# Order of gate tiles, bonus operands, masks and block inverses in an FNet and RWKV-7 encoder on eight cores

## The chip, the cores and the metric

One Trainium2 chip, eight cores, each of which runs the same program on its own inputs, with no exchange between them. The metric is the device time in microseconds of the slowest core, as a median over runs.

## What is computed

A two-layer encoder over 1,024 tokens of 1,024 features, in float32. Layer 0 mixes by a Fourier transform, layer 1 by an RWKV-7 recurrence in both directions; each has a gated feed-forward behind it. The change lies in the mixer of layer 1, cut here to what matters:

```python
y = wkv7_scan(both(r), orient(decay), orient(k_dir), both(v), both(-kk), orient(b_dir))
# per step: state = state*w + (state@a) b^T + v k^T ;  y_t = state@r_t
y = y[0] + flip(y[1])
y = (y - mean) * rsqrt(var + GN_EPS) * ln_w + ln_b
bonus = sum(r * (k_dir[0] + k_dir[1]) * r_k, axis=-1) * v        # per head of 64
g = sigmoid(xg @ g1) @ g2
out = ((y + bonus) * g) @ w_o
```

## The kernel before

Each core owns 128 tokens (two chunks of 64). Layer 0 and the projections of keys and values are computed by all cores for all tokens. Then come, as blocks that end for all engines together, `states`, `recurrence`, `own_output` and `own_feed_forward`. Inside a block each engine has its own queue, written out by hand, and engines wait for one another on counting semaphores (`wait_ge`); `after` is a wait that is left out for counts of zero or less.

**states** brings the state of both directions up to the core's own tokens. It goes over 8 tiles of 128 features (`KT` = 8); `body(i, early, mid, late, linked)` runs for i from -2 to 8, and in one body tile i is finished (`late`), i + 1 prepared, and the chain of tile i - 1 linked. The chain is `link(t, n)` on TensorE (line 2294), n from 0 to 13: each link multiplies the running state by a chunk's operator, ScalarE's `carry` (lines 1771 and 1776) copies it out scaled, with a snapshot after each odd n, and the next link waits for that copy. Links stand between the other work of the tile by `one_link()`. In the last body (i = 8) only links are left, and `gate(tiles)`, the product sigmoid(xg g1) g2, in two calls: six tiles in front of one link, two in front of the last. The weights g2 are loaded by SyncE after the last merge (lines 1618 and 1619). `own_bonus` on TensorE (line 2370, eight tiles, and the edge product at 2374) comes after the last link. On VectorE the last body that has work is i = 7: additions Y1, Y2, Y3 (line 1992) and four `operator` steps (line 2002) of the last tile, then for the core's own tokens `own_bk` for both directions (line 2111, four operations each, keys times growth), `own_g` for both (lines 2117 to 2127, receptance and key operands), and `own_bonus` (from line 2133 the operands, from 2150 the products). GpSimd at last sends the last snapshot (line 1685), fetches the states before the core's tokens by two indirect DMAs (line 1732, into `first`), clears old semaphores and waits for `first` (line 1736).

**recurrence** does the core's two chunks for 16 pairs of heads and direction (`NP`). `gram` (2952) makes the products within a chunk, `triangles` on VectorE masks them (3102), 16 operations for each chunk. The 16x16 blocks on the diagonal are inverted by `substitute` (3110 and 3114, 30 short operations): SyncE's `exchange` sends the blocks to a scratch tensor in DRAM by eight DMAs (2864), takes them in with one block to a partition as `sub` (2868), writes back `inv` and its transpose `invt` (2871, 2873), and spreads them by eight DMAs each over `DI` and `DIt` (2882). There is one `sub`, one `inv`, one `DI`, one `DIt` and one `M`, for both chunks in turn. Then for each chunk `merge` (M from DI and F), and `advance`: X from the state, three solving products U1 to U3 with additions on VectorE (3123), the last product by DIt, its copy to `UV` on ScalarE (3070), the state product (3011), the outputs (3021, 3024) with their copy (3080). VectorE's queue is: copy of `first`, masks of chunk 0, half the masks of chunk 1, substitution 0, the other half, substitution 1, and then the additions of chunk 0 and chunk 1. TensorE's is: grams, turns, the question of the first states (3036), merge 0, advance 0, merge 1, advance 1.

## Time and profile before

| | us |
|---|---|
| median of 3 runs | 1959.23 |
| the 3 runs | 1949.12 to 1960.73 |
| the profiled execution | 1963.01 |
| span of its slowest core (core 1) | 1961.3 |
| spans of all cores | 1936.1 to 1961.3 |
| TensorE busy | 1693.0 (86%) |
| VectorE busy | 1023.1 (52%) |
| ScalarE busy | 647.5 (33%) |
| GpSimd busy | 392.0 (20%) |

Times in the rows count from the start of the span of core 1. TensorE is busy most of the time, but that is an average over stages: in the two that the change touches, from 1644 to 1784 us, the engines take turns. The line numbers are those of the kernel before.

### The profile page before, as it was taken

Reading aid. Unit: us, or ns where it says so; the run is one execution under the profiler, and the core shown is the slowest. Engines: PE = TensorE matmul, PEld = TensorE weight load, DVE = VectorE, ACT = ScalarE, POOL = GpSimd, SP = SyncE. Lnnn points to the kernel's source line nnn. Section 1 sums busy time; section 2 is a strip of 40 time slices with the busy share of each in tenths; the row PEclk is TensorE's granted clock in tenths of the full one; section 3 lists DMA queues with packets and bytes.
Section 4 is the critical chain, followed back from the end, with each engine's and each line's share of the span. In section 5 each row is a group of like instructions: output and inputs, shape, how many; then the busy total and the mean of one; then the engine's idle time right before and its main releaser. Section 6 shows DMA issues by size and latency. Waiting matters only on the chain. (4 is left out here: it accounts for less than half of the span.)

```text
span 1961.3 us, 30603 instructions; the slowest of 8 cores (1936.1 to 1961.3 us)
## 1 busy us (share of the span) xinstructions
PE 1693.0 (86%) x12913; PEld 1400.7 (71%) x12913; DVE 1023.1 (52%) x1577; ACT 647.5 (33%) x1053; POOL 392.0 (20%) x274
## 2 busy tenths in 40 slices
PE   2988999999999999998699894778888987556898
PEld 1776878888888888886478772567677776456897
DVE  6454343444435343536899813765555558634354
ACT  4223222221222121223366513334444454112243
POOL 2142224222422341220000135111111110300000
PEclk9897789999999999999799995677777787577899
DMA  6042112102210221033324144111111120115695
GB/s 193 22 130 60 42 39 65 52 14 65 64 43 22 64 65 43 22 87 76 118 44 107 38 133 134 41 29 30 34 35 35 35 50 20 48 24 181 178 299 163
DMA packets 207226, 144.49 MB, mean 74 GB/s; under 512 B 106367, under 2 KB 189439, under 8 KB 207090
## 3 DMA queue, kind: packets, MB, share of 16 engines
q1 hardware_dynamic: 201938, 125.36, 23.5%
q0 software_dynamic: 5152, 17.18, 3.0%
q8 instruction: 102, 1.67, 0.4%
q14 instruction: 34, 0.28, 0.1%
HBM read 123.05 MB, written 19.47 MB: 73 GB/s over the span
## 5 line engine op out<-in xcount | busy, mean ns | idle before, releaser
L109 PE MATMUL f_up<-l_x_hi,f_w_hi 128*128 128x512 f32 x704 | 285.5, 406 | 3.7 <-DVE f_t L902 3.7
L110 PE MATMUL f_up<-l_x_lo,f_w_hi 128*128 128x512 f32 x704 | 284.5, 404 | 0.0
L111 PE MATMUL f_up<-l_x_hi,f_w_lo 128*128 128x512 f32 x704 | 284.4, 404 | 0.0
L893 DVE TENSOR_TENSOR f_up<-f_up,everywhere 128x1024 f32<-128x1024 f32 x44 | 54.1, 1230 | 295.7 <-PE f_up L111 295.7
L109 PEld LDWEIGHTS f_up<-l_x_hi,f_w_hi 128*128 128x128 f32 x704 | 137.0, 195 | 36.4 <-issue 4.5
L110 PEld LDWEIGHTS f_up<-l_x_lo,f_w_hi 128*128 128x128 f32 x704 | 137.1, 195 | 32.2 <-issue 0.3
L111 PEld LDWEIGHTS f_up<-l_x_hi,f_w_lo 128*128 128x128 f32 x704 | 136.9, 194 | 32.3
L725 ACT ACTIVATE f_t<-f_up,l_taps 128x1024 f32<-128x1024 f32 x44 | 53.1, 1206 | 323.3 <-DVE f_up L893 323.3
L109 PE MATMUL f_dn<-f_a_hi,f_wo_hi 128*128 128x512 f32 x352 | 138.9, 395 | 9.2 <-DVE f_a_lo L952 6.8
L795 POOL TENSOR_TENSOR f_w_lo<-l_ff_w,f_w_hi 128x1024 fp32r<-128x1024 f32 x42 | 109.2, 2620 | 162.1 <-ACT f_w_hi L717 162.1
L110 PE MATMUL f_dn<-f_a_lo,f_wo_hi 128*128 128x512 f32 x352 | 138.3, 393 | 0.0
L111 PE MATMUL f_dn<-f_a_hi,f_wo_lo 128*128 128x512 f32 x352 | 138.1, 392 | 0.0
L916 DVE TENSOR_TENSOR everywhere<-f_dn,everywhere 128x512 f32<-128x512 f32 x176 | 114.7, 683 | 23.5 <-PE f_dn L111 22.7
L899 DVE SCALAR_TENSOR_TENSOR f_t<-f_up,l_taps,f_t 128x1023 f32<-128x1023 f32 x44 | 56.4, 1281 | 115.7 <-ACT f_t L725 114.8
L801 POOL TENSOR_TENSOR f_a_lo<-f_t,f_a_hi 128x1024 fp32r<-128x1024 f32 x20 | 47.7, 2403 | 325.3 <-ACT f_a_hi L735 325.3
L717 ACT CAST f_w_hi<-l_ff_w 128x1024 fp32r<-128x1024 f32 x42 | 43.9, 1050 | 154.1 <-DMA l_ff_w<-ffn_in 153.9
L1771 ACT ACTIVATE st_SV<-st_pc,st_onward 64x64 f32<-64x64 f32 x208 | 63.9, 307 | 76.8 <-PE st_pc L2294 73.9
L2294 PE MATMUL st_pc<-st_SV,st_ops 128*64 128x64 f32 x448 | 45.2, 290 | 46.0 <-ACT st_SV L1771 23.4
L109 PEld LDWEIGHTS f_dn<-f_a_hi,f_wo_hi 128*128 128x128 f32 x352 | 67.0, 190 | 25.1 <-DVE f_a_lo L952 7.2
L111 PEld LDWEIGHTS f_dn<-f_a_hi,f_wo_lo 128*128 128x128 f32 x352 | 66.9, 190 | 14.1
L110 PEld LDWEIGHTS f_dn<-f_a_lo,f_wo_hi 128*128 128x128 f32 x352 | 67.0, 190 | 14.0
L2294 PEld LDWEIGHTS st_pc<-st_SV,st_ops 128*64 128x64 f32 x448 | 28.2, 169 | 61.9 <-ACT st_SV L1771 26.5
(559 smaller groups left out, 3555.1 us busy)
## 6 DMA issues: line engine op xcount, KB each, us to landing
l_ff_w<-ffn_in SPq DMA_DIRECT2D x44, 512.0 KB, 6.4
everywhere<-ffn_in SPq DMA_DIRECT2D x16, 1024.0 KB, 14.9
f_wo<-ffn_out SPq DMA_DIRECT2D x11, 1024.0 KB, 5.0
l_ff_wo<-ffn_out SPq DMA_DIRECT2D x11, 1024.0 KB, 15.7
l_ff_w<-ffn_in SPq DMA_DIRECT2D x6, 1024.0 KB, 13.8
l_mix_w<-w_rkv SPq DMA_DIRECT2D x10, 512.0 KB, 3.8
fn_x<-fnet_fold SPq DMA_DIRECT2D x8, 512.0 KB, 6.0
fn_xr<-x_feat SPq DMA_DIRECT2D x8, 512.0 KB, 4.6
```

The costliest lines, as they stand in the source:

```text
L109: pe.matmul(out, whi, xhi, start=first, stop=False)
L110: pe.matmul(out, whi, xlo, start=False, stop=False)
L111: return pe.matmul(out, wlo, xhi, start=False, stop=last)
L717: act.copy(w_hi[u][i][:, :, :], w[i][:, :, :]).then_inc(s_whi, 1)
L725: act.activation(t[u][i][:, :].rearrange("p (a b) -> p a b", a=2), up[i][:, :, :], ACT.Identity, bias=c[:, bass.ds(k, 1), 3], scale=c[:, b ...
L795: pool.tensor_tensor(w_lo[u][i][:, :, :], w[i][:, :, :], f32(w_hi[u][i][:, :, :]), ALU.subtract).then_inc(s_wlo, 1)
L801: pool.tensor_tensor(a_lo[u][:, :], t[u][1][:, :], f32(a_hi[u][:, :]), ALU.subtract).then_inc(s_alo, 1)
L893: dve.tensor_tensor(flat, flat, rstd[:, :], ALU.mult).then_inc(s_scl, 1)
L899: dve.scalar_tensor_tensor(t[u][i][:, 1:S], flat[:, 0:S - 1], c[:, bass.ds(k, 1), 0], t[u][i][:, 1:S], ALU.mult, ALU.add).then_inc(s_conv, 1)
L916: dve.tensor_tensor(h[:, n, cc], dn[g % 4][:, :], h[:, n, cc], ALU.add).then_inc(s_add, 1)
L1771: act.activation(SV[q][half[hh], n + 1, hh, :], pc[half[hh], :], ACT.Copy, scale=onward[half[hh], t, n:n + 1]).then_inc(s["carry"], 1)
L2294: mm = pe.matmul(pc[half[hh], :], ops[q][:, n, hh, :], SV[q][:, n, hh, :], start=True, stop=True)
```

## The change

In `states`: the last body on TensorE has one link and one gate tile in turn, tile n - 1 behind link n for n from 1 to 8, and the bonus behind link 11, into banks of its own so that it waits for none of VectorE's products. On VectorE the four `own_bk` operations of direction 0 go between the last additions, and the bonus operands (now `own_edges`) ahead of `own_g`. GpSimd leaves the block without waiting for `first`; `s_first` is handed to `recurrence`, whose three readers wait for it.

In `recurrence`: VectorE masks both chunks before the first substitution and does both substitutions one after the other. `sub`, `inv`, `DI`, `DIt` and the scratch tensors exist twice; M of chunk 1 takes the place of DI of chunk 0, `invt` that of `sub`, U3 that of U1. The sends are halved between SyncE and ScalarE. SyncE writes back and spreads in the order: inverse 0, DI 0, inverse 1, DIt 0, DI 1, DIt 1. The last product waits for DIt on its own. Merge 0 stands ahead of the loop, merge 1 ahead of chunk 0's state product. The copy to `UV` is shared by ScalarE (lower half) and VectorE (upper half).

```diff
+        def bonus_bank(u):
+            tiles = PARTS[u]
+            bank = pm[:, 1, :, :].rearrange("p c t -> p (c t)") if u == 2 else pa[:, u, :]
+            return tiles, bank[:, 0:size(tiles) * WIN].rearrange("p (k t) -> p k t", t=WIN)
...
                 old_sems.clear(pool)
-                pool.wait_ge(s_first, 16 * NZ)
...
-                def own_bk(z):
+                def own_bk(z, some=range(4)):
...
+                    some(i == KT - 1, own_bk, 0, (0,))
                     some(mid, substitute, i + 1, range(8, 10))
                     for g in range(2):
                         some(late, add, "Y2", Y2, i, g)
                         some(mid, substitute, i + 1, range(10 + g, 11 + g))
+                    some(i == KT - 1, own_bk, 0, (1,))
                     for g in range(2):
                         some(late, add, "Y3", Y3, i, g)
                         some(mid, substitute, i + 1, range(12 + g, 13 + g))
+                    some(i == KT - 1, own_bk, 0, (2,))
                     some(late, operator, i, 0)
+                    some(i == KT - 1, own_bk, 0, (3,))
...
-                        for z in range(NZ):
-                            own_bk(z)
+                        own_bk(1)
+                        own_edges()
                         for z in range(NZ):
                             own_g(z)
                         own_bonus()
...
+                    if i == KT:
+                        for n in range(NPOS):
+                            one_link()
+                            if 1 <= n <= KT:
+                                gate(n - 1)
+                            if n == NPOS - 3:
+                                own_bonus()
+                        return
...
+        def send_half(eng, n, hh):
+            eng.wait_ge(s["tri"], 16 * n + 16)
+            for k in range(NB):
+                p0 = HD * hh + 16 * k
+                eng.dma_start(scr["blocks"][n, hh, k].rearrange("j s t -> s j t"),
+                              LR[n][p0:p0 + 16, :, 0, 16 * k:16 * k + 16]).then_inc(s[f"wr{n}"], 16)
...
                 for n in range(NCH):
-                    exchange(n, n % 2)
+                    send_half(sp, n, 0)
+                    take_in(n)
+                sp.wait_ge(s["mem"], MEM_DONE)
+                put_back(0)
+                spread(0, DI, "inverse", "ir")
+                put_back(1)
+                spread(0, DIt, "inverse_t", "irt")
+                spread(1, DI, "inverse", "ir")
+                spread(1, DIt, "inverse_t", "irt")
...
+                        if out == "pe_u":
+                            pe.wait_ge(s[f"irt{n}"], 128)
...
+                    if n + 1 < NCH:
+                        merge(n + 1)
                     for g in range(2):
-                        pe.wait_ge(s["u"], 4 * n + 2 * g + 2)
+                        pe.wait_ge(s["u"], 2 * n + g + 1)
+                        pe.wait_ge(s["uv"], 2 * n + g + 1)
...
                 pe.wait_ge(s["tri"], 16 * NCH)
+                pe.wait_ge(s_first, 16 * NZ)
...
-                        for hh in range(2):
-                            act.copy(UV[q][half[hh], gs, hh, :], pq[half[hh], g, :, :]).then_inc(s["u"], 1)
+                        act.copy(UV[q][HL, gs, 0, :], pq[HL, g, :, :]).then_inc(s["u"], 1)
+                    if n + 1 < NCH:
+                        merged(n + 1)
...
                 for n in range(NCH):
                     turned(n, n % 2)
+                    send_half(act, n, 1)
...
-                dve.tensor_copy(St[:, :, :], first[:, :, :]).then_inc(s["in"], 1)
                 dve.wait_ge(s["mem"], MEM_MASK)
                 triangles(0, 0, range(8))
-                triangles(1, 1, range(4))
-
-                dve.wait_ge(s["mem"], MEM_DONE)
+                dve.wait_ge(s_first, 16 * NZ)
+                dve.tensor_copy(St[:, :, :], first[:, :, :]).then_inc(s["in"], 1)
+                triangles(1, 1, range(8))
+                dve.wait_ge(s["mem"], MEM_INV)
                 substitute(0)
-                triangles(1, 1, range(4, 8))
                 substitute(1)
```

## Rows read from the trace of the kernel before

**Rows 1.** Spans of the cores, the slowest.

```profile
core 1: 1961.3 us, clock 0.871
```

**Rows 2.** Timeline, tail of states: start, duration, engine, line, operation [idle before].

```profile
1644.12 0.60 SPq L1619 DMA_DIRECT2D st_mid<-g  x1
...
1652.45 0.48 PE L2294 MATMUL st_pc<-st_SV,st_ops 128*64 128x64 f32 x4 [1.08 <-ACT st_snap L1776]
...
1655.25 0.48 PE L2294 MATMUL st_pc<-st_SV,st_ops 128*64 128x64 f32 x4 [1.08 <-ACT st_snap L1776]
...
1655.66 0.80 PE L2385 MATMUL st_pg<-st_hida,st_AR 128*128 128x130 f32 x2
...
1664.42 0.48 PE L2294 MATMUL st_pc<-st_SV,st_ops 128*64 128x64 f32 x4
```

**Rows 3.** The same timeline, from the last link to the next stage.

```profile
1672.21 0.87 ACT L1854 COPY l_own<-st_pg 128x390 f32<-128x390 f32 x2 [2.26 <-PE st_pw L2386]
...
1672.52 3.83 PE L2370 MATMUL st_pa<-st_once,st_blk 128*128 128x130 f32 x16
...
1673.39 0.32 ACT L1776 ACTIVATE st_snap<-st_pc,st_decay 128x64 f32<-128x64 f32 x1
...
1679.19 0.97 POOL L1732 DMA_INDIRECT l_first<-scr_snaps,fetch  x1 [0.27 <-issue]
...
1684.57 0.20 POOL L2899 MEMSET wkv_mask<- 128x128 f32 x1 [4.41 <-POOLq L1541]
```

**Rows 4.** The tile of the first states: its DMAs from issue to landing.

```profile
DMA to landing us min/median/max: 2.6/3.7/3.8
```

**Rows 5.** Timeline of recurrence up to the first addition.

```profile
1686.76 0.69 DVE L3102 TENSOR_TENSOR everywhere<-wkv_pg,wkv_mask 64x512 f32<-64x512 f32 x1 [1.44 <-PE wkv_pg L2952]
...
1696.73 0.69 DVE L3102 TENSOR_TENSOR wkv_LR<-wkv_pq,wkv_mask 64x512 f32<-64x512 f32 x1
...
1704.58 0.16 DVE L3110 TENSOR_TENSOR wkv_prod<-wkv_inv,wkv_sub 128x1 f32<-128x1 f32 x1 [1.38 <-DMA wkv_sub<-scr_blocks]
...
1713.69 0.38 DVE L3116 COPY wkv_invt<-wkv_inv 128x256 f32<-128x256 f32 x1
...
1720.10 4.33 SPq L2882 DMA_DIRECT2D wkv_DIt<-scr_inverse_t  x8
...
1726.28 3.52 PEld L2971 LDWEIGHTS wkv_pm<-wkv_F,wkv_DI 64*64 64x64 f32 x64 [3.26 <-issue]
...
1732.85 2.08 PE L2971 MATMUL wkv_pm<-l_own,wkv_M 64*64 64x64 f32 x64
...
1741.87 1.29 DVE L3123 TENSOR_TENSOR wkv_U<-wkv_pm,l_own 128x512 f32<-128x512 f32 x2
```

**Rows 6.** Timeline of recurrence, from chunk 0's state product to the end.

```profile
1750.33 2.36 PE L3011 MATMUL wkv_pq<-wkv_UV,wkv_BT 128*64 128x64 f32 x64 [0.18 <-ACT wkv_UV L3070]
...
1754.87 4.67 SPq L2882 DMA_DIRECT2D wkv_DIt<-scr_inverse_t  x8
...
1762.75 3.53 PE L2971 MATMUL wkv_pm<-wkv_F,wkv_DI 64*64 64x64 f32 x61 [6.32 <-DMA wkv_DIt<-scr_inverse_t]
...
1766.27 2.08 PE L2991 MATMUL wkv_pq<-wkv_SV,everywhere 128*64 128x64 f32 x64
...
1775.55 2.39 ACT L3070 COPY wkv_UV<-wkv_pq 64x512 f32<-64x512 f32 x4 [6.56 <-PE wkv_pq L2971]
...
1782.92 0.59 ACT L3080 COPY l_y<-wkv_py 128x512 f32<-128x512 f32 x1 [0.29 <-PE wkv_py L3024]
```

**Rows 7.** Timeline of VectorE in states: the shortest idle slot used, and own_bk.

```profile
1641.04 0.69 DVE L2002 TENSOR_TENSOR st_ops<-st_pm,st_one 128x512 f32<-128x512 f32 x1 [1.00 <-PE st_pm L2282]
...
1644.20 6.21 DVE L2111 TENSOR_TENSOR l_early<-st_once 64x1024 f32<-64x1024 f32 x5
```

**Rows 8.** DMA issues of 1640 to 1660 us: size, us from issue to landing.

```profile
st_mid<-g SPq DMA_DIRECT2D x1, 128.0 KB, 4.0
```

**Rows 9.** Busy time in a stretch: us, PE, PEld, DVE, ACT, POOL, then PE clock.

```profile
1655.00:1664.00 9.00, 8.75 (x27) 6.10 (x28) 8.70 (x11) 0.81 (x3) 0.00 (x0) 0.50 0.00 0
```

More of the change, by code:

```diff
@@ L1323, with states @@
 G_OWN, G_POS, G_FIRST, G_VALUE = 0, 4, 4 + NPOS, 6 + NPOS
-def states(nc, sems, old_sems, put_sems, io, scr, fetch, keys, first, k_o, hn_o, wide_h, v_o, hid_o, r_o, g_o, early_tile, pc_o,
+def states(nc, sems, old_sems, put_sems, s_first, io, scr, fetch, keys, first, k_o, hn_o, wide_h, v_o, hid_o, r_o, g_o, early_tile, pc_o,
            edge):
@@ L2365, in own_bonus @@
                     pe.wait_ge(s["kx"], 12)
+                    pe.wait_ge(s["md"], MD_N * KT)
                     for u in range(3):
-                        after(pe, s["bonus"], 2 + u - 1 if u >= 2 else 0)
-                        tiles, bank = ring(u)
+                        tiles, bank = bonus_bank(u)
                         for t in range(tiles.start, tiles.stop):
@@ L2376, in own_bonus, with gate @@
                     mm.then_inc(s["hp"], 1)
-                def gate(tiles):
+                def gate(t):
                     pe.wait_ge(s["soft"], 2)
@@ L2382, in gate @@
                     pe.wait_ge(s["r_out"], KT)
-                    for t in tiles:
-                        f = slice(t * P, (t + 1) * P)
-                        pe.matmul(tile(g_bank, t), g2a[:, f], hida[:, :], start=True, stop=False)
-                        mm = pe.matmul(tile(g_bank, t), g2b[:, f], hidb[:, :], start=False, stop=True)
-                    if tiles.stop == KT:
+                    f = slice(t * P, (t + 1) * P)
+                    pe.matmul(tile(g_bank, t), g2a[:, f], hida[:, :], start=True, stop=False)
+                    mm = pe.matmul(tile(g_bank, t), g2b[:, f], hidb[:, :], start=False, stop=True)
+                    if t == KT - 1:
                         mm.then_inc(s["gate"], 1)
@@ L2441, in body @@
                     one_link()
-                    if i == KT:
-                        gate(range(0, 2 * PER))
                     if i == KT - 2:
@@ L2477, in body @@
                         merge(i, "Y2")
-                    if i == KT:
-                        gate(range(2 * PER, KT))
                     one_link()
@@ L2798, in _, with recurrence @@
                 dve.sem_inc(s_n, 1)
-def recurrence(nc, sems, old_sems, scr, pc, first, St, spare, G, BK, ask, y_o, before):
+def recurrence(nc, sems, old_sems, s_first, scr, pc, first, St, spare, G, BK, ask, y_o, before):
     NP = NZ * KT
@@ L2875, in exchange @@
-                    sp.wait_ge(s["iw"], 32 * n + 32)
-                    after(sp, s["pe_u"], 2 * n)
-                    for dst, src in ((DI, "inverse"), (DIt, "inverse_t")):
-                        for hh in range(2):
-                            for k in range(NB):
-                                p0 = HD * hh + 16 * k
-                                sp.dma_start(dst[p0:p0 + 16, :, 16 * k:16 * k + 16],
-                                             scr[src][hh, k].rearrange("j s t -> s j t")).then_inc(s["ir"], 16)
+                            sp.dma_start(dst[n][p0:p0 + 16, :, 16 * k:16 * k + 16],
+                                         scr[name][n, hh, k].rearrange("j s t -> s j t")).then_inc(s[f"{landed}{n}"], 16)
@@ L2918, in _ @@
                         channel_multiplier=-1))
-                for t in (DI, DIt):
+                for t in (*DI, *DIt):
                     ordered(lambda t=t: pool.memset(t[:, :, :], 0.0))
@@ L3221, in program @@
             early_tile = top.sb("early", [P, 5 * NPOS * CH])
-            states(nc, states_sems, mix_sems, put_sems, io, scr, fetch, everywhere, first, k_o, hn_o, wide_h, v_o, hid_o, r_o, g_o,
+            s_first = put_sems.make("st_s_first")
+            states(nc, states_sems, mix_sems, put_sems, s_first, io, scr, fetch, everywhere, first, k_o, hn_o, wide_h, v_o, hid_o, r_o, g_o,
                    early_tile, pc, edge)
@@ L3230, in program @@
             BK = early_tile[:, 0:4 * KT * OWN].rearrange("p (c j f t) -> p c j f t", c=OWN // CH, f=2, t=CH)
-            recurrence(nc, later_sems, states_sems, scr, pc, first, last, spare[:, widths[0] + widths[1]:], G, BK, edge[0], y_o, before)
+            recurrence(nc, later_sems, states_sems, s_first, scr, pc, first, last, spare[:, widths[0] + widths[1]:], G, BK, edge[0], y_o, before)
             states_sems.free()
```

111 lines of the change are left out of this document (56 added, 55 removed).

## The prediction

> **What bounds the kernel now.** I read the spans of the cores first, then the timeline of the stretch that the diff touches. The eight cores have the same program and the slowest sets the time [rows 1]; the eight run the same tail, so one core's sum serves for all. The stages are blocks that end together, so a stage's end is its latest engine, and a stage that gets shorter pulls everything after it forward by the same amount. The touched stretch runs from 1644 us (last operators of `states`) to 1783 us (last copy of `recurrence`). Neither stage is held by a busy engine there: each is a chain of small steps that wait for one another.
>
> The tail of `states` is TensorE's chain of 14 links. From link to link ScalarE's copies set the pace: two links take 1655.25 - 1652.45 = 2.80 us, so about 1.23 us after an even link and 1.56 us after an odd one, which also has a snapshot. Six gate tiles stand in a block between two of them and take 1664.42 - 1655.66 = 8.76 us, 1.46 us each, while the chain stands still; two more stand before the last link [rows 2]. After the last link ScalarE copies the gate out (1673.39 - 1672.21 = 1.18 us for its three copies), takes the snapshot at 1673.39, and GpSimd stores it and fetches the first states. Its second fetch is issued by 1680.16, lands at 1679.19 + 3.8 = 1682.99, and the next stage starts at 1684.57 [rows 3, 4]. TensorE's bonus (3.83 us) lies beside this, off the path.
>
> In `recurrence` (98.95 us, 1684.57 to 1783.51) the chain is VectorE's 32 masks and two substitutions, and the DMAs between them. The substitution of chunk 0 ends at 1714.07; eight loads of DI and eight of DIt follow (their last issue ends at 1724.43) and the merge starts 1.85 us after that, at 1726.28. Chunk 1 goes through the same exchange afterwards, and VectorE, whose queue has substitution 1 ahead of chunk 0's additions, makes the first of these only at 1741.87, although TensorE had their input ready from 1732.85 on [rows 5]. Then the merge of chunk 1 waits 6.3 us for chunk 1's DIt, after TensorE has done chunk 0 (1756.4); its X product begins at 1766.27 and the stage's last copy starts at 1782.92 [rows 6].
>
> **Part 1, the tail of states.** Nothing is added to TensorE; the eight gate tiles go behind links 1 to 8, the bonus behind link 11. VectorE's key operands of direction 0 (`own_bk`) go into four of its idle slots in the last tile, each operation 1.24 us (6.21 / 5). Three slots are longer than that; the one ahead of the second operator is 1.00 us [rows 7], so this operator comes 0.24 us late, and only TensorE's product after next waits for it: no cost. VectorE thus has four operations (4.97 us) less after 1644.20, and the bonus operands, now ahead of `own_g`, are ready at 1644.3 + 4 x 1.24 + 4.4 = 1653.7 (three operations of 1.24 us and a dozen tiny ones on 128x8). TensorE asks for them only after link 11, so this wait is free.
>
> Gate tile 0 has a new wait: its weights. The second load is issued at 1644.12 and lands 4.0 us later, at 1648.1 [rows 2, 8]; link 1 comes at about 1644.2 + 1.2 = 1645.4, so the chain stands for some 2.3 us, which the old order hid. Then link 2 comes at 1648.1 + 1.46 = 1649.6. From there a step is the longer of ScalarE's 1.23 or 1.56 us and TensorE's own 0.41 (link) + 1.46 (tile) = 1.87 us: link 9 at 1649.6 + 7 x 1.87 = 1662.7, link 11 at + 1.56 + 1.23 = 1665.5. The bonus and the edge product take 0.4 + 4.1 us: link 12 at 1670.0. ScalarE then copies link 12 (1.2 us) and the gate (1.18 us): snapshot at 1672.4, against 1673.39. **Gain 1.0 us.** Most of what the overlap gives is paid back by the wait for the weights and by the bonus, which was off the path and now stands before the last two links.
>
> GpSimd no longer waits for the fetches to land. From landing to start of the next stage it is 1684.57 - 1682.99 = 1.58 us [rows 3, 4]; I keep that as the cost of leaving the block, and count it from the end of the second issue: 1680.16 + 1.58 = 1681.74. **Gain 2.8 us**, at least 0 (if leaving waits for the transfer in any case), at most 4.4 (if leaving costs nothing). The clears of old semaphores lie beside the issues. The readers that now wait: ScalarE's first copies and TensorE's question of the states have over 8 us of slack; VectorE's copy of the states (0.71 us) stands after 16 masks, when the fetch has long landed.
>
> **Part 2, recurrence.** I write T for the stage's start. VectorE's first 16 masks end at T + 12.9 (1697.42 before). Then the copy of the states, 0.65 us, which had been hidden before the first mask, and all 16 masks of chunk 1, 10.7 us as for chunk 0 (1686.76 to 1697.42) [rows 5]: T + 24.3. Before, eight masks and 1.38 us of waiting stood there and the substitution began at T + 20.0. The blocks of chunk 0 are back by then (T + 20.0 before, earlier with half of the sends on ScalarE). Substitution 0 takes 9.5 us: T + 33.8. Merge 0 came 12.21 us after it; the eight DIt loads (4.33 us) now stand behind: 7.9 us, **T + 41.7, as before**. Four microseconds more of masks, four less of loads.
>
> Substitution 1 follows at once: its blocks come 7.15 us after the masks in the old way (1697.42 to 1704.58), at T + 31.5 at the latest, with 2.3 us to spare. It ends at T + 43.3 instead of T + 57.3. Additions of chunk 0 are asked for first at merge + 6.57 + 1.2 us = T + 49.4, and VectorE is free: **7.9 us gained** on chunk 0. SyncE then writes inverse 1 (0.8 us), DIt 0 (8 issues, 4.33 us) and DI 1 (4.33 us): issued at T + 48.5 and T + 52.8, landed 1.85 us later, T + 50.3 and T + 54.7. A product takes (1775.55 - 1766.27 - 1.2) / 4 = 2.02 us [rows 6], the 1.2 being its first half until the copy. TensorE needs DIt 0 after three of them from T + 48.2, at T + 54.3, and DI 1 one later, at T + 56.4. Both in time, DI 1 by 1.7 us only.
>
> Merge 1 (one more product) now stands before chunk 0's state product: T + 58.4. State product and outputs took 1756.43 - 1750.33 = 6.1 us, so X of chunk 1 starts at T + 64.5; before it was 1766.27 - 1684.57 = T + 81.7. The rest took 17.24 us from there [rows 6] and takes 16.8, as the four half copies to UV (2.39 us on ScalarE) are shared with VectorE. The end is T + 81.3 against T + 98.95: **gain 17.6 us**. The extra fills on GpSimd (a few of a microsecond or less) end long before anything asks for them.
>
> **Sum.** 1.0 + 2.8 + 17.6 = 21.4 us. The profiled execution took 1963.0 us (span 1961.3), 3.8 us over the median of 1959.2: I expect a span near 1940 for a like execution and 1938 us as the median. `own_output` and the last feed-forward only start earlier.
>
> **One rule against one row.** The gate stretch has TensorE busy 8.75 of 9.00 us at a granted clock of 0.50, the 1.2 GHz level; it had fallen there in the sparse links before [rows 2, 9]. The Trainium skill (TensorE: Matmul & The Clock Gate, What's actually happening) says that the throttled clock is the default and that activity releases it. By that rule the new, denser chain could run at the upper level; by the row dense gate tiles alone don't bring it.
>
> **The rivals.**
> 1. The clock rises (16 in 100). TensorE would be dense from 1648 to 1670. At 2.4 GHz a tile takes no less than half of 1.46 us, so ScalarE's 1.4 us sets the steps: 7 x 0.47 = 3.3 us, and the bonus half, 1.9 us. 1933 us. Against it: the busy stretch of [rows 9].
> 2. The stage's exit waits for the fetch all the same (12 in 100): 2.8 us lost, 1941 us. For it: nothing shows the exit without the wait.
> 3. The burst of loads becomes the bound (15 in 100). 24 loads now follow one another, and merge 1 before stood 6.3 us for DIt although its last issue ended some 3 us earlier, not 1.85. With 4.67 us for eight issues and 3.2 us to land, DI 1 is there at T + 56.6 and merge 1 starts 0.2 us late; with twice the landing, 3.5 us late: 1942 us.
> 4. Gate tiles don't overlap ScalarE's copies (5 in 100): a step of 1.40 + 1.46 = 2.86 us instead of 1.87, 7 us later: 1945 us. Against it: different engines, different banks.
> 5. Slower than before (3 in 100): ScalarE's four DMA issues for each chunk. The trace has none on ScalarE; SyncE's take 4.33 / 8 = 0.54 us, GpSimd's 0.97. Up to about 1.5 us each they hide under substitution 0; beyond, each further us delays inverse 1, and with it DIt 0 and DI 1, by 4. It takes 7.4 us per issue to eat 21.4 us; above, the kernel is slower.
>
> The forecast itself has 49 in 100, from 1932 to 1944. The range 1928 to 1948 takes in rivals 1 to 4 with the bounds of the exit (0 to 4.4 us), and the spread of the three runs of before (1949 to 1961), which a median can share. One per cent, about what a measurement of this kernel can tell from no change, is 19.6 us: 1939.6 us. The forecast lies just beyond. Rival 1 and most of the forecast make faster 0.58; the rest, rivals 2 to 4, is within 1%, 0.39; rival 5 0.03.
>
> **What would show it.** Right: links 2 to 9 at 1.87 us with a tile behind each, link 2 late by the weights; the next stage 3 to 4 us earlier; merge 0 at T + 42; substitution 1 directly behind substitution 0; merge 1 before the state product without a wait; X of chunk 1 near T + 64; a stage of 81 us. Wrong: a wait for DIt or DI at TensorE, VectorE waiting for chunk 1's blocks, a wait of TensorE before the bonus, or a stage start that still follows the landing of the fetch.

## The result and the profile after

The changed kernel takes 1936.19 us (median of 4 runs, 1927.34 to 1939.33) against 1958.64 us (4 runs, 1949.12 to 1960.73): ratio 0.9887, with a 95% interval of 0.9841 to 0.9934, that is 13 to 31 us less. The prediction was 1938 us. The one per cent that the prediction asked for is just passed (1.13%), and the interval (0.66 to 1.59%) leaves it open. The profiled execution of the changed kernel took 1934.22 us, with a span of 1932.5 us on core 1, again the slowest. In some executions of every kernel the cores of one die are granted a lower clock and take longer; medians below are over all executions, ratios and their intervals leave these out.

The difference of two slowest cores is a coarse measure: on core 1 the first link of the last tile comes 9.65 us earlier than before (1634.73 against 1644.38), through stages that the change doesn't touch. So this document compares lengths of stages, each as the median over the eight cores of one profiled execution. T is the first instruction of `recurrence` (the fill of `wkv_mask`), "tail" the time from the first load of g2 to T.

| us, median over 8 cores | before | after | difference | predicted |
|---|---|---|---|---|
| tail: first load of g2 to last link | 28.57 | 27.64 | -0.9 | -1.0 (with the next row) |
| last link to issue of the snapshot's store | 1.73 | 1.62 | -0.1 | |
| that issue to T | 10.30 | 9.49 | -0.8 | -2.8 |
| `recurrence`: T to the next stage | 99.34 | 81.09 | -18.2 | -17.6 |
| sum | | | -20.1 | -21.4 |

The stages that follow kept their lengths (52.7 and 118.8 us before, 52.3 and 118.4 after). `recurrence` takes 80.7 to 81.8 us on seven cores and 83.8 on core 1, whose lines are shown below; core 1 loses the difference behind X of chunk 1, in idle time of TensorE whose cause isn't shown.

Timeline of the changed kernel, core 1, tail of `states` (start, duration, engine, line, operation, idle time before it and what ended it):

```profile
1634.46 0.54 SPq L1624 DMA_DIRECT2D st_mid<-g  x1
1634.54 4.96 DVE L2115 TENSOR_TENSOR l_early<-st_once 64x1024 f32<-64x1024 f32 x4
...
1634.73 0.34 PE L2306 MATMUL st_pc<-st_SV,st_ops 128*64 128x64 f32 x4 [0.71 <-issue]
...
1635.80 0.34 PE L2306 MATMUL st_pc<-st_SV,st_ops 128*64 128x64 f32 x4 [0.73 <-ACT st_SV L1775]
...
1638.38 0.77 PE L2395 MATMUL st_pg<-st_hida,st_AR 128*128 128x130 f32 x2 [2.25 <-DMA st_mid<-g]
...
1639.81 0.48 PE L2306 MATMUL st_pc<-st_SV,st_ops 128*64 128x64 f32 x4
...
1655.71 0.48 PE L2306 MATMUL st_pc<-st_SV,st_ops 128*64 128x64 f32 x4 [0.74 <-ACT st_SV L1775]
...
1656.13 2.97 PE L2382 MATMUL st_pa<-st_once,st_blk 128*128 128x130 f32 x12
...
1660.16 0.48 PE L2306 MATMUL st_pc<-st_SV,st_ops 128*64 128x64 f32 x4
...
1661.39 0.34 PE L2306 MATMUL st_pc<-st_SV,st_ops 128*64 128x64 f32 x4 [0.74 <-ACT st_SV L1775]
...
1662.54 0.31 ACT L1780 ACTIVATE st_snap<-st_pc,st_decay 128x64 f32<-128x64 f32 x1
1663.14 0.98 POOL L1690 DMA_DIRECT2D scr_snaps<-st_snap  x1 [35.55 <-ACT st_snap L1780]
1667.01 1.06 POOL L1737 DMA_INDIRECT l_first<-scr_snaps,fetch  x1 [2.90 <-DMA scr_snaps<-st_snap]
1668.35 0.97 POOL L1737 DMA_INDIRECT l_first<-scr_snaps,fetch  x1 [0.27 <-issue]
1672.63 0.20 POOL L2921 MEMSET wkv_mask<- 128x128 f32 x1 [3.31 <-POOLq L1546]
```

Read against [rows 2] and [rows 3]: the block of gate tiles that held the chain for 8.76 us is gone. In its place stand a wait of 2.25 us for the second half of the weights, a step of 1.87 us behind each gate tile, and 1660.16 - 1655.71 = 4.45 us between links 11 and 12, where the bonus now lies. The last line is what [rows 3] end with: GpSimd no longer waits for `first` by an instruction, and the next stage still starts only 1672.63 - 1669.32 = 3.3 us after the second fetch is issued.

The same core in `recurrence`:

```profile
1685.52 1.87 ACTq L2863 DMA_DIRECT2D scr_blocks<-wkv_LR  x4
...
1696.94 0.16 DVE L3140 TENSOR_TENSOR wkv_prod<-wkv_inv,wkv_sub 128x1 f32<-128x1 f32 x1
...
1706.31 0.15 DVE L3140 TENSOR_TENSOR wkv_prod<-wkv_inv,wkv_sub 128x1 f32<-128x1 f32 x1
...
1708.69 3.74 SPq L2896 DMA_DIRECT2D wkv_DI<-scr_inverse  x8
...
1714.20 3.68 PE L2994 MATMUL wkv_pm<-wkv_F,wkv_DI 64*64 64x64 f32 x64 [14.89 <-issue]
...
1716.65 5.12 SPq L2896 DMA_DIRECT2D wkv_DIt<-scr_inverse_t  x8
...
1721.60 0.69 DVE L3153 TENSOR_TENSOR wkv_U<-wkv_pm,l_own 128x512 f32<-128x512 f32 x1 [5.83 <-PE wkv_pm L2994]
...
1721.81 3.88 SPq L2896 DMA_DIRECT2D wkv_DI<-scr_inverse  x8
...
1728.77 2.08 PE L2994 MATMUL wkv_pm<-wkv_F,wkv_DI 64*64 64x64 f32 x64
1730.78 2.08 PE L3040 MATMUL wkv_pq<-wkv_UV,wkv_BT 128*64 128x64 f32 x64
```

Substitution 1 follows substitution 0 without a gap (1696.94, 1706.31); before, eight masks and 12.16 us of waiting stood between them, as this line of core 1 shows:

```profile
1731.64 0.89 DVE L3110 TENSOR_TENSOR wkv_prod<-wkv_inv,wkv_sub 128x1 f32<-128x1 f32 x1 [12.16 <-DMA wkv_sub<-scr_blocks]
```

The additions wait for TensorE (5.83 us idle) and no longer the other way round. On core 1 merge 1 stands without a wait before chunk 0's state product, where [rows 6] have it after 6.32 us of waiting for DIt. By events, counted from T, medians over the cores:

| us after T | before | after | predicted |
|---|---|---|---|
| substitution 0 done | 29.5 | 33.8 | 33.8 |
| merge 0 starts | 42.1 | 41.3 | 41.7 |
| substitution 1 done | 57.7 | 43.1 | 43.3 |
| first addition of chunk 0 | 57.7 | 48.9 | 49.4 |
| merge 1 starts | 78.2 | 56.0 | 56.4 |
| X of chunk 1 starts | 81.8 | 63.7 | 64.5 |
| last copy of the outputs starts | 98.5 | 80.2 | |

### The profile page after: what moved, and what is told of

Its sections match the earlier page's. It is cut to its first block and busy times, and to the rows that moved or that the text cites. A ratio compares the mean times of both kernels' runs of the same rounds, so it can differ in the third digit from the quotient of the medians.

```text
span 1932.5 us, 30627 instructions; the slowest of 8 cores (1915.0 to 1932.5 us)
## 1 busy us (share of the span) xinstructions
PE 1669.0 (86%) x12913; PEld 1378.4 (71%) x12913; DVE 1022.2 (53%) x1581; ACT 645.0 (33%) x1049; POOL 395.7 (20%) x277
## 5 line engine op out<-in xcount | busy, mean ns | idle before, releaser
L109 PE MATMUL f_up<-l_x_hi,f_w_hi 128*128 128x512 f32 x704 | 280.4, 398 | 3.9 <-DVE f_t L902 3.9
L110 PE MATMUL f_up<-l_x_lo,f_w_hi 128*128 128x512 f32 x704 | 279.5, 397 | 0.0
L111 PE MATMUL f_up<-l_x_hi,f_w_lo 128*128 128x512 f32 x704 | 279.4, 397 | 0.0
L109 PEld LDWEIGHTS f_up<-l_x_hi,f_w_hi 128*128 128x128 f32 x704 | 133.0, 189 | 36.5 <-issue 4.5
L110 PEld LDWEIGHTS f_up<-l_x_lo,f_w_hi 128*128 128x128 f32 x704 | 133.1, 189 | 32.2 <-issue 0.2
L111 PEld LDWEIGHTS f_up<-l_x_hi,f_w_lo 128*128 128x128 f32 x704 | 133.0, 189 | 32.3
L899 DVE SCALAR_TENSOR_TENSOR f_t<-f_up,l_taps,f_t 128x1023 f32<-128x1023 f32 x44 | 56.4, 1281 | 125.0 <-ACT f_t L725 124.1
L2306 PEld LDWEIGHTS st_pc<-st_SV,st_ops 128*64 128x64 f32 x448 | 28.1, 169 | 55.2 <-ACT st_SV L1775 25.0
```

The source lines that it names most:

```text
L109: pe.matmul(out, whi, xhi, start=first, stop=False)
L110: pe.matmul(out, whi, xlo, start=False, stop=False)
L111: return pe.matmul(out, wlo, xhi, start=False, stop=last)
L899: dve.scalar_tensor_tensor(t[u][i][:, 1:S], flat[:, 0:S - 1], c[:, bass.ds(k, 1), 0], t[u][i][:, 1:S], ALU.mult, ALU.add).then_inc(s_conv, 1)
L2306: mm = pe.matmul(pc[half[hh], :], ops[q][:, n, hh, :], SV[q][:, n, hh, :], start=True, stop=True)
```

## The experiments

Ten more kernels ran; the last of them and the change were then timed on one chip. All give stage lengths, from one profiled execution each; for those that were timed the ratio to the kernel before stands beside them.

### The two parts, one at a time

`states` of the change, with the wait for `first` kept, and the old `recurrence`:

```diff
                 old_sems.clear(pool)
+                pool.wait_ge(s_first, 16 * NZ)
...
-                for n in range(NCH):
-                    send_half(sp, n, 0)
-                    take_in(n)
...
+                for n in range(NCH):
+                    exchange(n, n % 2)
```

> The states part of the change alone: interleaved gate tiles, bonus behind link 11, key operands in idle slots; recurrence as before, and GpSimd waits for the fetches before the stage ends, as before. Theory (the tail gains little, recurrence nearly all): from the load of the gate weights to the start of recurrence about 39.8 us on every core against 40.4 to 40.9 before (1.0 to 1.2 us shorter, all of it ahead of the last snapshot), recurrence 98 to 101 us as before, the whole 0 to 3 us shorter, 1957 us. Rival (the tail carries a large part of the 22 us and recurrence only the rest): the whole 8 us or more shorter, below 1951 us.

Measured: tail 39.6 us against 40.6 before and 38.7 in the change, `recurrence` 99.6 us. Ratio 1.0001, interval 0.9985 to 1.0017 (10 runs). The profile shows the gain of 1.0 us in the chain; the time of the slowest core cannot.

The other way round, the new `recurrence` behind the old `states`:

```diff
-                        for n in range(NPOS):
-                            one_link()
-                            if 1 <= n <= KT:
-                                gate(n - 1)
-                            if n == NPOS - 3:
-                                own_bonus()
...
+                pool.wait_ge(s_first, 16 * NZ)
```

> The recurrence part alone, with the states stage of before and its wait for the fetches. Theory: recurrence 81 us on every core against 98 to 101, all 18 us of it arriving at the end, about 1940 us; the tail of states 40.5 us as before. Rival (the two parts depend on each other, the shorter tail changing how the recurrence starts, or the rest of the gain lies outside both stages): less than 14 us, above 1945 us.

Measured: tail 40.5 us, `recurrence` 80.7 us, 18.6 less than before. Ratio 0.9942, interval 0.9909 to 0.9975 (12 runs): 11 us for the slowest core, although the median over all cores of the comparable runs fell by 19.0 us (1941.2 to 1922.2). The eight cores spread by some 15 us in a run, and the one that happens to be last need not be a typical one. The two parts touch neither each other's stage nor each other's gain: 1.0 and 18.6 us here, and 0.8 for the exit, below.

### The wait for the fetch

The change with the removed wait put back:

```diff
                 old_sems.clear(pool)
+                pool.wait_ge(s_first, 16 * NZ)
```

> The changed kernel with one line put back: GpSimd waits for the two fetches before it leaves the states stage. Theory (leaving the stage follows the landing of GpSimd's own transfers even without the wait, which only saves a short tail of about 1.1 us): start of recurrence 1.1 us later relative to the last snapshot's store, 10.3 to 10.6 us instead of 9.5. Rival (the prediction's 2.8 us): 12.3 us.

Measured: from the snapshot's store to T 10.26 us against 9.49 in the change and 10.30 before. So the wait is worth 0.8 us, not 2.8. What replaces it is in the raw records of GpSimd, which the timeline leaves out; core 1, start before T and duration in us, labels mine:

```
                         before       wait restored   change       fetch moved (below)
store of the snapshot   -10.57 0.98   -10.59 0.98    -9.49 0.98   -4.53 0.98
second fetch issued      -5.38 0.97    -5.40 0.97    -4.28 0.97    -
branch out of the block  -1.52 0.04    -1.52 0.04       -          -1.36 0.04
DRAIN                    -1.36 1.12    -1.36 1.12    -3.54 3.29    -1.21 0.95
```

GpSimd ends its part of a block with a DRAIN. With the wait the transfers have landed and it takes 1.12 us. Without the wait it starts at once and takes 3.29 us (3.06 to 3.39 over the cores), to 0.9 us behind the last packet of the fetch. What it follows is the landing and not the issue: over the eight cores it ends 0.9 us behind the last packet, but 2.8 to 3.2 us behind the end of the second issue. If that reading holds, a stage that leaves nothing of GpSimd's in flight must be left several us earlier. The fetches were therefore moved into `recurrence`, where GpSimd issues them between its two F products; VectorE's copy of them goes behind substitution 1, ScalarE's behind its copies of the turned blocks (left out of the lines below), and GpSimd clears the old semaphores ahead of its wait for the snapshot:

```diff
+                old_sems.clear(pool)
                 for done in s_snap:
                     pool.wait_ge(done, 16 * KT // 2)
-                for z in range(NZ):
-                    at = bass.IndirectOffsetOnAxis(fetch[:, G_FIRST + z:G_FIRST + z + 1], 0)
...
-                old_sems.clear(pool)
...
+                    if n:
+                        for z in range(NZ):
+                            at = bass.IndirectOffsetOnAxis(fetch[:, G_FIRST + z:G_FIRST + z + 1], 0)
...
+                        pool.wait_ge(s_first, 16 * NZ)
...
-                dve.wait_ge(s_first, 16 * NZ)
-                dve.tensor_copy(St[:, :, :], first[:, :, :]).then_inc(s["in"], 1)
                 triangles(1, 1, range(8))
                 dve.wait_ge(s["mem"], MEM_INV)
                 substitute(0)
                 substitute(1)
+                dve.wait_ge(s_first, 16 * NZ)
+                dve.tensor_copy(St[:, :, :], first[:, :, :]).then_inc(s["in"], 1)
```

> The changed kernel with GpSimd's two gathers of the final states (first) moved from the end of the states stage into the recurrence, where GpSimd issues them after its first F product and waits for them; the clearing of the old semaphores goes ahead of the wait for the snapshot, and the readers' copies go behind VectorE's substitution 1 and ScalarE's turned blocks. My theory: leaving a stage waits for the landing of GpSimd's own transfers even where no instruction waits for them, so with none under way the time from the issue of the last snapshot store to T falls from 9.5 us to 4 to 5 us, while the recurrence stays at 81 us because first is wanted only after substitution 1. Rival: the exit costs what it costs for other reasons (the barrier, the clearing of semaphores), so that only the two issues go: 7 us or more.

Measured: store to T 4.54 us on every core (4.53 to 4.55), tail 33.9 us, `recurrence` 80.7 us. GpSimd on core 1:

```profile
1658.40 0.98 POOL L1690 DMA_DIRECT2D scr_snaps<-st_snap  x1 [36.22 <-ACT st_snap L1776]
1662.93 0.20 POOL L2917 MEMSET wkv_mask<- 128x128 f32 x1 [3.56 <-POOLq L1546]
...
1687.12 1.08 POOL L2959 DMA_INDIRECT l_first<-scr_snaps,fetch  x1 [4.39 <-DVE wkv_LR L3135]
1688.48 0.96 POOL L2959 DMA_INDIRECT l_first<-scr_snaps,fetch  x1 [0.27 <-issue]
```

The rival, that only the two issues go (7 us or more left), is out. The clears are not what was saved: in the change the second issue ends 0.3 us behind the last of them, and the DRAIN goes on for another 3.1 us. The fetch now costs nothing: it is issued when the last mask is done (1686.83), lands under substitution 0, and VectorE wants it only behind substitution 1.

### The tail's two other costs

The bonus behind the last link instead of behind link 11:

```diff
-                            if n == NPOS - 3:
-                                own_bonus()
+                        own_bonus()
```

> The changed kernel with TensorE's bonus behind the last link (in its own banks) instead of behind link 11. Theory (the bonus is 4.1 us on the chain of links, and behind the last link it is covered by the snapshot store and the fetches, some 10 us): from the gate weights' load to the start of recurrence 4 us shorter, 34.6 us on the cores instead of 38.7; VectorE's bonus products end before GpSimd leaves. Rival (the gate copies or VectorE's operands hold the snapshot anyway): under 1 us.

Measured: tail 36.1 us, 2.6 less than the change, where 4.1 was expected. Links 10 to 13 of the slowest core (7), and the bonus:

```profile
1655.43 0.48 PE L2306 MATMUL st_pc<-st_SV,st_ops 128*64 128x64 f32 x4 [1.08 <-ACT st_snap L1780]
1656.66 0.48 PE L2306 MATMUL st_pc<-st_SV,st_ops 128*64 128x64 f32 x4 [0.75 <-ACT st_SV L1775]
1658.23 0.48 PE L2306 MATMUL st_pc<-st_SV,st_ops 128*64 128x64 f32 x4 [1.09 <-ACT st_snap L1780]
1659.45 0.48 PE L2306 MATMUL st_pc<-st_SV,st_ops 128*64 128x64 f32 x4 [0.74 <-ACT st_SV L1775]
1659.87 2.97 PE L2382 MATMUL st_pa<-st_once,st_blk 128*128 128x130 f32 x12
```

Links 11 and 12 are 1.57 us apart (1656.66, 1658.23) against 4.45 in the change: 2.9 us, not 4.1, since 1.1 us of the bonus had lain in ScalarE's copies, where TensorE waits in any case. My expectation had forgotten that a step without the bonus is not zero.

The gate tiles two links later, so that the weights land under links 2 and 3:

```diff
-                            if 1 <= n <= KT:
-                                gate(n - 1)
+                            if 3 <= n <= KT + 2:
+                                gate(n - 3)
```

> The changed kernel with each gate tile two links later (gate tile n behind link n + 3 instead of n + 1), all else as in the change. In the trace of the change link 2 waits 2.25 us behind gate tile 0, whose weights are still on their way. My theory: links 2 and 3 run at the chain's own step (1.07 to 1.57 us) while the weights land, then eight steps of 1.87 us follow, so the last link comes 2.4 us earlier and the stretch from the first load of g2 to the first instruction of the recurrence takes 36.3 us instead of 38.7 (median over the eight cores); recurrence 81 us. Rival: the wait is for the second gate load's landing and moves with the queue, so that gate tile 0 still holds a link for over 1 us and the stretch stays at 38 us or more.

Measured: tail 36.1 us, 2.6 less. Links 2 and 3 run at the pace of the copies and the first gate tile has no wait (core 1):

```profile
1627.52 0.34 PE L2306 MATMUL st_pc<-st_SV,st_ops 128*64 128x64 f32 x4 [0.73 <-ACT st_SV L1775]
1628.94 0.48 PE L2306 MATMUL st_pc<-st_SV,st_ops 128*64 128x64 f32 x4 [1.08 <-ACT st_snap L1780]
1630.16 0.48 PE L2306 MATMUL st_pc<-st_SV,st_ops 128*64 128x64 f32 x4 [0.74 <-ACT st_SV L1775]
1630.58 0.80 PE L2395 MATMUL st_pg<-st_hida,st_AR 128*128 128x130 f32 x2
```

So the change had two costs of its own in the chain, 2.6 us each. A third went into the eight steps with a tile, 1.87 us instead of some 1.40: 3.8 us. Against the old block of 8.76 us and the two tiles before the last link only 1.0 was left as a gain.

### What makes the recurrence 18 us shorter

First the old order of the masks, with both sets of inverse blocks:

```diff
-                triangles(1, 1, range(8))
+                triangles(1, 1, range(4))
                 dve.wait_ge(s["mem"], MEM_INV)
                 substitute(0)
+                triangles(1, 1, range(4, 8))
                 substitute(1)
```

> The changed kernel with the old order of VectorE's masks (chunk 0, half of chunk 1, substitution 0, the other half of chunk 1, substitution 1), but both sets of inverse blocks kept. It splits the recurrence's gain between the order and the second set. My theory: the second set carries most of it, the order some 3 us. Substitution 0 starts 5 us earlier than in the change, but chunk 1's blocks leave only after the second half of its masks (about T + 35, T being the recurrence's first instruction) and come back some 6.5 us later as they did in the kernel before, so substitution 1 ends near T + 50 instead of T + 43, the first addition comes at T + 51 instead of T + 49 and merge 1 at T + 59 instead of T + 56: recurrence 83.5 to 84.5 us (median over the cores; the change 81.1, before 99.3). Rival: the order alone is what removes the wait of chunk 1 and the second set is little: then the recurrence is over 90 us here.

Measured: `recurrence` 89.5 us, between my figure and the rival's. Substitution 1 did end at T + 51.5, but merge 0 came at T + 48.2. SyncE's queue on core 1 (T = 1667.9) says why:

```profile
1702.91 1.79 SPq L2863 DMA_DIRECT2D scr_blocks<-wkv_LR  x4
...
1707.74 0.34 SPq L2882 DMA_DIRECT2D wkv_sub<-scr_blocks  x1
1708.18 0.38 SPq L2888 DMA_DIRECT2D scr_inverse<-wkv_inv  x1
```

The inverse of chunk 0 was ready at 1697.5 and left at 1708.18, behind chunk 1's blocks: in the change that queue order is free only because VectorE masks both chunks first. The experiment was not clean, so SyncE's order was made to fit it:

```diff
-                for n in range(NCH):
-                    send_half(sp, n, 0)
-                    take_in(n)
+                send_half(sp, 0, 0)
+                take_in(0)
                 sp.wait_ge(s["mem"], MEM_DONE)
                 put_back(0)
                 spread(0, DI, "inverse", "ir")
+                send_half(sp, 1, 0)
+                take_in(1)
+                spread(0, DIt, "inverse_t", "irt")
                 put_back(1)
-                spread(0, DIt, "inverse_t", "irt")
                 spread(1, DI, "inverse", "ir")
```

> The old mask order again, with two sets, but now SyncE's queue follows it: inverse 0 and DI 0 go ahead of chunk 1's blocks. In the run with the queue of the change, inverse 0 was ready at T + 28.6 and left at T + 39.3, behind the fetch of chunk 1's blocks, so that merge 0 came at T + 47.0 and the first addition at T + 54.2. My theory: with its own queue merge 0 comes near T + 36.5; what is left is that substitution 1 ends near T + 50 instead of T + 43, so the first addition comes at T + 50.5 (the change: T + 49.0) and merge 1 at T + 58.5 (the change: T + 56.1): recurrence 83.5 us. Rival: chunk 1's blocks are late in any queue and hold the stage: 87 us or more.

(The events that this expectation quotes from the run before are counted from a T that is 1 us late: merge 0 came at T + 48.0 on core 1 and the first addition at T + 55.2.) Measured: 87.9 us, above my 83.5 and inside the rival's range, 87 or more. Merge 0 comes at T + 38.5 (36.5 expected), substitution 1 ends at T + 53.7 (50), merge 1 starts at T + 62.8 (58.5). Rows of the timeline, core 1 (T = 1703.2):

```profile
1738.30 3.58 PE L3067 MATMUL wkv_pg<-l_ask,l_first 64*64 64x1 f32 x64 [12.47 <-DVE wkv_LR L3134]
1738.94 2.72 SPq L2863 DMA_DIRECT2D scr_blocks<-wkv_LR  x4
...
1742.97 0.34 SPq L2882 DMA_DIRECT2D wkv_sub<-scr_blocks  x1
...
1745.57 2.36 POOL L2962 TENSOR_TENSOR wkv_F<-wkv_LR,wkv_off 128x1024 f32<-128x1024 f32 x1 [22.06 <-PE wkv_pm L2995]
...
1745.84 2.12 DVE L3141 TENSOR_TENSOR wkv_prod<-wkv_inv,wkv_sub 128x9 f32<-128x9 f32 x1
...
1757.36 3.68 PE L2995 MATMUL wkv_pq<-wkv_U,wkv_M 64*64 64x64 f32 x64 [7.72 <-DVE wkv_U L3154]
```

TensorE's question of the first states asks for all masks, stands ahead of merge 0 and holds it until T + 38.5. Then VectorE, in substitution 1, stands for 2 us inside an operation of 0.17 us, while GpSimd makes F of chunk 1 (2.03 to 2.37 us on each of the eight cores); TensorE waits 7.72 us for the additions behind it, and its next product takes 3.68 us instead of 2.08. The order of the masks with its queue is worth 87.9 - 81.1 = 6.8 us. Of that the late end of substitution 1 is only a part: the 2 us beside F and the slower product belong to this arrangement too, and so does the question, which the changed kernel has in the same place.

The second set of DI by itself: all orders of the change, but DI of chunk 1 loaded only after chunk 0's last product (`sub`, `inv` and DIt stay double):

```diff
+                after(sp, s["pe_u"], 2)
                 spread(1, DI, "inverse", "ir")
```

> The changed kernel, all its orders kept, but SyncE loads DI of chunk 1 only after chunk 0's last product, as one set of inverse blocks would force it to. It prices the second set by itself. My theory: the eight issues start at T + 56.2 and take 3.9 us, the last lands 2 us later, so merge 1 comes near T + 62 instead of T + 56.1 and the recurrence takes 87 us instead of 81.1 (median over the cores). Rival: DI 1's loads had room to spare elsewhere and the stage grows by less than 3 us.

Measured: merge 1 at T + 62.2, as expected, but 90.1 us (87 expected), 9.0 more than the change. The missing 3 us are behind the wait. Merge 1 in the timeline of core 0:

```profile
1747.16 3.68 PE L2995 MATMUL wkv_pm<-wkv_F,wkv_DI 64*64 64x64 f32 x64 [6.43 <-DMA wkv_DI<-scr_inverse]
```

The busy time of that core in four stretches, the wait, merge 1, from there to X of chunk 1, and on to the last copy (columns: stretch, its length, busy time of PE, PEld, DVE, ACT, POOL with the number of instructions, PE clock, DMA share, GB/s):

```profile
1740.80:1747.10 6.30, 0.00 (x0) 0.00 (x0) 0.66 (x1) 0.55 (x1) 0.00 (x0) 0.81 0.26 25
1747.10:1750.80 3.70, 3.64 (x66) 3.53 (x66) 0.00 (x0) 0.58 (x1) 0.00 (x0) 0.50 0.35 32
1750.80:1756.70 5.90, 5.90 (x192) 5.90 (x192) 2.68 (x4) 3.38 (x6) 0.00 (x0) 0.93 0.02 6
1756.70:1773.80 17.10, 16.32 (x520) 15.71 (x516) 8.22 (x12) 6.76 (x12) 0.00 (x0) 1.00 0.02 4
```

The same work of the change, core 0 (merge 1, to X of chunk 1, to the last copy):

```profile
1717.00:1719.00 2.00, 2.00 (x72) 1.94 (x67) 0.70 (x2) 1.16 (x2) 0.00 (x0) 1.00 0.35 38
1719.00:1725.00 6.00, 5.88 (x197) 5.74 (x195) 2.67 (x4) 3.65 (x6) 0.00 (x0) 1.00 0.09 9
1725.00:1742.10 17.10, 16.06 (x518) 15.51 (x514) 8.21 (x12) 6.54 (x11) 0.00 (x0) 1.00 0.02 5
```

In the change TensorE has hardly a gap between merge 0 and X of chunk 1 and works at the full clock there (1.00, the 2.4 GHz level). With the wait the clock falls within it (0.81 is the mean of 1.00 at first and 0.50 from 1744.8 on) and is at 0.50 (the 1.2 GHz level) when merge 1 comes, which takes 3.68 us instead of 2.08; it is back before X. The Trainium skill (TensorE: Matmul & The Clock Gate, What's actually happening) says that the throttled clock is the default and that activity releases it; the trace agrees here: 0.50 right behind the gap, 1.00 once the products run again. From merge 1 to X it takes 9.5 us instead of 7.9 (medians; granted clock 0.73 to 0.80 on the eight cores, 1.00 in the change). On core 0 that is all: 6.5 us of wait and 1.6 us of clock make the 8.1 us by which its stage is longer. Over the cores a wait of 6.3 us became 9.0: 1.7 of the rest is this clock, and some 0.7 us lies behind X, where the cause isn't shown (cores 2 and 3 are granted 0.81 there, a value that no core of the change has; on four others TensorE is idle 0.4 to 1.5 us longer).

So each of the two, the order and the second DI, costs 7 to 9 us when it is undone alone. Together they need not add up, and the other parts of the change in `recurrence` were not undone one by one: the sends halved with ScalarE, DIt 0 behind inverse 1, merge 1 ahead of the state product, and the shared copy to `UV`.

### The three costs taken out together

The fetch in `recurrence`, the gate tiles two links later, the bonus last:

> The changed kernel with all three: gate tiles two links later, the bonus behind the last link, the gathers in the recurrence. Theory: the last link comes 2.4 us (gates) + 2.9 us (bonus) earlier, and the exit is shortened by up to 5 us, unless the bonus behind the last link (4.1 us of TensorE and its copies) now ends the stage, which would leave 3 us of that: the stretch from g2's first load to T takes 29.5 us (28 to 31) instead of 38.7, the recurrence stays at 81 us, and the time is 8 to 10 us below the change's 1936, a ratio of 0.983 to 0.986 to the kernel before. Rival: the stage's end is bound by another transfer (own_bk or the bonus's stores) and the sum saturates at 34 us or more: a ratio of 0.987 or above.

Measured: tail 28.4 us (28.3 to 28.9), `recurrence` 80.9 us. The tail is 10.3 us shorter than the change's, the sum of the three single steps (2.6 + 2.6 + 4.9 = 10.1), and nothing new took their place: from the last link to T it is 6.1 us, so the bonus and its copies end under the store of the snapshot and the exit. The time was 1941.64 us against 1965.75 us, ratio 0.9883, interval 0.9843 to 0.9923 (6 runs), on a chip that ran the kernel before slower than the one of the result did (1965.75 against 1958.64 us). The change's ratio of 0.9887 is from another chip, so the two settle nothing, and the change and this version were timed on one chip:

> The changed kernel itself, unaltered, timed on the same chip as the version with all three further edits, so that the two can be set against each other. Expected: tail 38.7 us, recurrence 81.1 us, a ratio to the kernel before of 0.988 to 0.989.

> The version with all three further edits, unaltered, on the same chip as the change. Its tail took 28.3 us against 38.7 in the profiled executions, so every core should end 10.4 us earlier: its median 10 us below that of the change (7 to 13, for the spread of the stages before), ratio to the kernel before near 0.983. Rival: the slowest core is set by something that the tail doesn't move, and the two medians are within 4 us.

Measured: the kernel before 1976.28 us (17 runs), the change 1963.20 us (12 runs, ratio 0.9922, 0.9883 to 0.9961), the version with all three 1955.32 us (8 runs, ratio 0.9878, 0.9804 to 0.9951); stages again 38.7 and 28.5 us of tail, 81.4 and 80.5 us of `recurrence`. That is 7.9 us below the change, at the lower end of the 7 to 13 expected; the ratios rest on 10 executions of the change (median 1960.0 us) and only 2 of the version with all three (1950.2 us), 9.8 us apart. The stage lengths, nearly the same on every core, show that 10 us went; that the median of the slowest core moved by as much is not shown, since the two intervals overlap.

## Why the prediction was right, and where its steps were not

1. **Tail of `states`, gain 1.0: measured 1.0.** Its parts hold too: link 2 comes 5.08 us after link 0 (5.4 predicted) because of a wait of 2.25 us (2.3 predicted) for the weights, the steps are 1.87 us, and links 11 and 12 are 4.45 us apart (4.5 predicted). `own_bk` did go into VectorE's idle slots (the batch left at 1634.54 has four operations, as predicted) and TensorE never waited before the bonus.
2. **Exit without the wait, gain 2.8: this step failed; measured 0.8.** The prediction kept 1.58 us as the cost of leaving the block and counted it from the end of the second issue instead of from the landing. Its own sign of being wrong, a stage start that still follows the landing of the fetch, is there. The runs show that GpSimd's DRAIN takes the landing in any case: 9.49 us from store to T without the wait, 10.26 with it, 4.54 with no fetch in flight. The bounds (0 to 4.4) held it, and rival 2 was nearly what happened; what could be saved is the way from the last packet to the end of the DRAIN: 1.6 us before (last packet 1.9 us ahead of T, end of the DRAIN 0.25), 0.9 us in the change.
3. **Recurrence, gain 17.6: measured 18.2.** Every event of the table lies within 0.8 us of its forecast. The prediction's 98.95 and 81.3 us end with the last copy on core 1; the medians to that point are 99.1 and 80.8. In one term it departed from its own row without a word: it took 2.02 us for merge 1, which [rows 6] have with 3.53 us behind a wait of 6.32. It came out (2.08), because the change leaves TensorE no gap ahead of merge 1; 1.5 us of the gain are this clock, as the run with DI 1 held back shows from the other side. One sub-step was tighter than predicted. DIt 0 took 5.12 us for eight issues instead of 4.33 (the profile of before has 4.33 to 5.18 over the cores, and core 1, from which the prediction read, the least), so the loads of DI 1 ended late: the last was issued at T + 53.5 (median), and a load lands 2.1 us after its issue, against a merge 1 at T + 56.0. Of the 1.7 us to spare next to nothing was left. Core 3 shows a wait, and with the same `recurrence` behind the old `states` one core waited 0.79 us:

```profile
1719.88 2.08 PE L2994 MATMUL wkv_pm<-wkv_F,wkv_DI 64*64 64x64 f32 x64 [0.25 <-DMA wkv_DI<-scr_inverse]
```

4. **Sum, 21.4: measured 20.1 in stages, 22.5 between the medians** (interval 13 to 31). That the sum is off by only 1.3 us comes from an exit 2.0 too large against a recurrence 0.6 too small, and that the predicted time is off by only 2 us, with an interval 18 us wide, is partly luck.
5. **Rivals.** Rival 1 (the clock rises in the gate tiles): on core 1 the granted clock stayed at 0.50 in the stretch with links and gate tiles and in the bonus, and was 1.00 only for some 3 us behind it, where TensorE had nothing but the last link left; on four cores (0, 2, 4 and 6) it stayed at 0.50 to the end of the stage. So the rival is out:

```profile
1648.00:1656.00 8.00, 6.17 (x32) 4.18 (x31) 6.23 (x8) 3.55 (x12) 0.00 (x0) 0.50 0.00 0
1656.10:1660.60 4.50, 4.50 (x24) 4.26 (x22) 1.62 (x4) 0.93 (x3) 0.00 (x0) 0.50 0.01 4
1661.00:1664.00 3.00, 0.34 (x4) 0.20 (x4) 0.00 (x0) 1.77 (x5) 0.86 (x1) 1.00 0.00 0
```

   Rival 3 (the loads as the bound) was near, as above, and cost 0.25 us on one core of the change. Rival 4 is out by the steps of 1.87 us. Rival 5 (ScalarE's issues) is out: four take 1.87 us, 0.47 each, less than SyncE's; the point at which they would have mattered was 1.5.

## What to carry to other kernels

Interleaving work into a chain gains only what the chain's idle time can hold; what a piece has beyond that, and each wait that the old order had hidden, is paid again, so place the pieces only after their inputs are surely there and put what nobody in the chain needs behind it. Removing GpSimd's wait for its own transfer at the end of a stage gave only 0.8 us here, since leaving the stage still took the landing; move the transfer itself past the boundary, to where its reader leaves room. When two rounds of exchange share one buffer and one queue, price the order and the second buffer together with the queue that serves them: undoing one alone lost 7 to 9 us of the 18 here. And price a wait of TensorE with the clock behind it: 6.3 us of it cost 1.7 us more.

## What the runs showed of the hardware

- The end of a block waits for the landing of GpSimd's own transfers even where no instruction does: its DRAIN took 3.29 us with two indirect DMAs under way, 1.12 and 0.95 us with none, and ended 0.9 us behind their last packet on all eight cores.
- A gap of 5.7 to 6.9 us in TensorE's work cost a further 1.7 us behind it: the granted clock was 0.50 in merge 1 and 0.73 to 0.80 from its start to X of chunk 1, where the change without the gap has 1.00. In the bonus of the change, on core 1, TensorE was busy 4.50 of 4.50 us at a granted clock of 0.50.
- While GpSimd made a product of two operands (1745.57 to 1747.93), a VectorE operation of 128x9 elements with two operands took 2.12 us and ended at 1747.96; the same operation takes 0.17 us otherwise. On all eight cores of that run the first two-operand operation of VectorE behind the start of the product ran to its end (2.03 to 2.37 us), while reductions with one operand, inside the product on four of the cores, took 0.15 to 0.16 us as ever. The Trainium skill (SBUF — State Buffer, SBUF: two separate sides) describes a port pair that the two hold for a whole instruction, the other being blocked; these rows agree.
